# Six rearrangements in a fused two-block transformer kernel: filler matmuls and direct products at the head, rounding moved between engines, weight units split and reordered

## The diff under test

Six things change. (1) At the head, unit 5 of `ada_w` is multiplied by TensorE (`direct(5)`) and no longer by VectorE; the filler calls go from 13 to more than 30, one of them after each half of a direct product and one after each of the eight feature sums; the reciprocal comes after the product of unit 4. (2) The weights of the projection of p become two units of 512 columns instead of one of 1024. (3) The 128-column unit of the MLA down projection comes last of four instead of third. (4) In the dilated mixer the rounded copies `dqr` are made by VectorE from `dqk` and no longer by ScalarE. (5) There, ScalarE evicts the next pair's first tile before it evicts the turned values (`v_out`). (6) The second feed-forward layer of the first block has two filler calls at its end instead of nine.

```diff
--- before.py
+++ after.py
@@ -51,7 +51,7 @@
     ffn = []
     for n in FF_PARTS:
         ffn += [("ffn_in", DC, 256)] * n + [("ffn_out", n, 128)] * DC
-    mlp = [("ple", 2, 1024)] + [("gate", DC, 256)] * 4
+    mlp = [("ple", 2, 512)] * 2 + [("gate", DC, 256)] * 4
     for n in FF2_PARTS:
         mlp += [("mlp_in", DC, 256)] * (n // 2) + [("mlp_out", n, 128)] * DC
     plan += ffn
@@ -59,7 +59,7 @@
     plan += [("att_out", 4, 512)] * 2 + ffn
     plan += [("hy_in", DC, 256)] * 2 + [("hy_in", DC, 128)] + [("hy_in", DC, 256)] * 6
     plan += [("hy_out", DC, 256)] * 4 + mlp
-    plan += [("mla_down", DC, 256)] * 2 + [("mla_down", DC, 128), ("mla_down", DC, 256)]
+    plan += [("mla_down", DC, 256)] * 3 + [("mla_down", DC, 128)]
     for _ in range(4):
         plan += [("mla_q", 4, 384), ("mla_kv", 2, 512)]
     plan += [("mla_out", DC, 256)] * 4 + mlp
@@ -578,7 +578,7 @@
                 sp.wait_ge(s.wlo_ok, n.up(s.wlo_ok))
                 unit(u % 2, offs[u], size)
 
-            n.up(s.ada_acc, 5)
+            n.up(s.ada_acc, 4)
 
             def ring(k):
 
@@ -885,21 +885,27 @@
                             at = c * 256 + f * P
                             mm = pe.matmul(B5[:, 2 * k + f:2 * k + f + 1], ada_first[k][:, at:at + P],
                                            silu_c[:, c:c + 1], start=(c == 0), stop=(c == DC - 1))
+                        keep_busy(1, LB[3])
                     return mm
 
                 ada_sum(0, 0, acc_first)
+                keep_busy(2, LB[3])
+                direct(2)
                 keep_busy(1, LB[3])
-                direct(2)
                 ada_sum(1, 2, acc_first)
+                keep_busy(2, LB[3])
                 ada_sum(0, 6, acc_first)
+                keep_busy(1, LB[3])
                 for c in range(DC):
                     feature_sum(c)
+                    keep_busy(1, LB[3])
+                direct(5)
                 ada_sum(1, 8, acc_first)
-                keep_busy(4, LB[3])
-                ada_sum(0, 10, acc_first)
-                root_rows(1)
+                keep_busy(2, LB[3])
+                root_rows(2)
                 direct(7).then_inc(s.ada_read, 1)
-                ada_sum(1, 12, acc_first)
+                keep_busy(2, LB[3])
+                ada_sum(0, 12, acc_first)
                 keep_busy(6, LB[3])
 
             def hgrn_mixer():
@@ -1358,12 +1364,12 @@
                 base = n.at(s.p_ok)
                 n.up(s.p_ok, 2)
                 for k in range(DC):
-                    if k == 0:
+                    if k % 4 == 0:
                         pe.wait_ge(s.wlo_ok, n.up(s.wlo_ok))
                     bank_free()
                     for c in range(2):
                         pe.wait_ge(s.p_ok, base + c + 1)
-                        at, slot = c * D + k * P, st.u % 2
+                        at, slot = c * 512 + (k % 4) * P, (st.u + k // 4) % 2
                         mm = three(LB[(st.tile + k) % 4][:, :], whi[:, slot, at:at + P], wlo[:, slot, at:at + P],
                                    *hidden(14 + c), c == 0, c == 1)
                     mm.then_inc(s.mm, 1)
@@ -1373,7 +1379,7 @@
                     elif k == 1:
                         pe.wait_ge(s.rr_ok, n.up(s.rr_ok))
                         spread_rows(B7, r_rows[:, :]).then_inc(s.rr_mm, 1)
-                st.u, st.tile = st.u + 1, st.tile + DC
+                st.u, st.tile = st.u + 2, st.tile + DC
 
             def sparse_mixer():
                 switch(s.ev_a)
@@ -1533,7 +1539,7 @@
                         lin(8, hidden, s.y_ok, layer_sums)
                         layer_rows()
 
-            def ffn(sums=None, fill=2):
+            def ffn(sums=None):
                 switch(s.ev_d)
                 lin_loop(FF_PARTS[0], hin, s.h_ok, sums and sums(0))
                 switch(s.ev_a)
@@ -1547,7 +1553,7 @@
                         ada_sum(t // 2, 44 + t - 1, acc_ffn)
 
                 lin(8, hidden, s.y_ok, after)
-                root_rows(fill)
+                root_rows(2)
 
             pe.wait_ge(s.ready, 1)
             pe.wait_ge(s.ones_in, 16)
@@ -1568,7 +1574,7 @@
             if stop > 3:
                 norm_sums()
                 root_rows(4)
-                ffn(None, 9)
+                ffn()
             if stop > 4:
                 pe.wait_ge(s.late_in, 32)
                 sparse_mixer()
@@ -1867,20 +1873,10 @@
                     if t % 2:
                         split_next()
                     dst = dqk[:, 6 * (p % 2) + k, :] if k < 6 else dvf[:, k - 6, :]
-                    if k in (4, 5) or p == 0 and k < 4:
-                        to = dqr[:, k, :]
-                        act.activation(blocks4(to) if k > 1 else to, mod4(bank[:, :]) if k > 1 else bank[:, :], ACT.Copy)\
-                            .then_inc(s.dqr_ok, 1)
                     if k in (0, 1, 6):
                         act.activation(dst, bank[:, :], ACT.Copy).then_inc(s.tile_ev, 1)
                     else:
                         act.activation(blocks4(dst), mod4(bank[:, :]), ACT.Copy).then_inc(s.tile_ev, 1)
-
-                def rounded(p):
-
-                    for k in range(4):
-                        act.wait_ge(s.tile_ev, 9 * p + k + 1)
-                        act.activation(dqr[:, k, :], dqk[:, 6 * (p % 2) + k, :], ACT.Copy).then_inc(s.dqr_ok, 1)
 
                 def next_out(p, k):
                     if p < 3:
@@ -1920,8 +1916,8 @@
                     tile_out(9 * p + 8)
                     act.wait_ge(s.nm_mm, 2 * p + 1)
                     act.activation(tns, LB[2][0:2, :], ACT.Copy).then_inc(s.tns_ok, 1)
+                    next_out(p, 0)
                     v_out(p)
-                    next_out(p, 0)
                     exps(p, 0)
                     exps(p, 1)
                     next_out(p, 1)
@@ -1935,7 +1931,6 @@
                     copy_o(p, 1)
                     if p < 3:
                         bias_high(p + 1)
-                        rounded(p + 1)
                     for k in (4, 5, 6):
                         next_out(p, k)
                 out_tiles(2, 4)
@@ -1965,7 +1960,7 @@
 
                 def projected_out(k):
                     act.wait_ge(s.mm, n.up(s.mm))
-                    if k == DC - 1:
+                    if k % 4 == 3:
                         split_next()
                     act.activation(projected[:, k, :], LB[(tile[0] + k) % 4][:, :], ACT.Copy).then_inc(s.ev_a, 1)
                     n.up(s.ev_a)
@@ -2064,9 +2059,8 @@
                 z_squares(2, lambda c: vec("ln1_b", c), True, True)
 
             def mla_mixer():
-                read(2, 2, ACT.Copy, lambda k: m[:, k, :])
+                read(3, 2, ACT.Copy, lambda k: m[:, k, :])
                 read(1, 1, ACT.Copy, lambda k: krr)
-                read(1, 2, ACT.Copy, lambda k: m[:, 4 + k, :])
                 load_root()
                 act.wait_ge(s.ev_a, n.at(s.ev_a) + 4)
                 for c in range(6):
@@ -2568,6 +2562,12 @@
                     v.tensor_tensor(blo[:, :, :], braw[:, :, :], bhi[:, :, :].bitcast(F32), ALU.subtract)\
                         .then_inc(s.blo_ok, 1)
 
+                def rounded(p, which):
+
+                    for i in which:
+                        v.wait_ge(s.tile_ev, 9 * p + i + 1)
+                        v.tensor_copy(dqr[:, i, :], dqk[:, 6 * (p % 2) + i, :]).then_inc(s.dqr_ok, 1)
+
                 def row_max(p):
 
                     for r in range(4):
@@ -2583,6 +2583,7 @@
                                     .then_inc(s.row_max, 1)
 
                 bias_low(0)
+                rounded(0, range(6))
                 tns = vec("poolw", 0, T)[0:2, :]
                 o_, l_ = sq[:, 0, :], sq[:, 1, :]
                 for p in range(4):
@@ -2601,11 +2602,14 @@
                         near = LB[2] if p == 3 and h else B6
                         chain(v.tensor_tensor(o_[up, :], near[up, :], tmp[up, h, :], ALU.add))
                         v.tensor_tensor(l_[up, :], near[low, :], tmp[low, h, :], ALU.add).then_inc(s.o_rd, 1)
+                    if p < 3:
+                        rounded(p + 1, range(5))
                     v.wait_ge(s.o_rd, 2 * p + 2)
                     chain(v.reciprocal(l_, l_))
                     chain(v.tensor_tensor(o_, o_, l_, ALU.mult))
                     split_chunk(o_, hidden(p), s.y_ok)
                     if p < 3:
+                        rounded(p + 1, (5,))
                         bias_low(p + 1)
                 v.wait_ge(s.y_ok, n.at(s.y_ok))
                 skip(8)
@@ -2857,11 +2861,11 @@
             v.memset(small[:, 28:29], 0.0).then_inc(s.sa_free, 2)
             v.memset(small[:, 29:30], 0.0).then_inc(s.ada_mm, 2)
             v.wait_ge(s.silu_ok, 1)
-            for i, k in enumerate((0, 1, 3, 4, 5, 6)):
+            for i, k in enumerate((0, 1, 3, 4, 6)):
                 ada_products(ada_first[k], ada_first_in[k], i, B6, acc_first)
-                if k == 5:
+                if k == 4:
                     recip()
```

(7 more changed lines are left out.)

## What the kernel has to compute

```python
def reference(x, c, ada_w, ada_b, norm_pre, ..., mla_w_out_2):
    x = first_block(x, c, ada_w, ada_b, ...)      # hybrid mixer, ffn, dilated attention, ffn
    return second_block(x, p_2, ln1_g_2, ...)     # hybrid mixer, mlp, MLA, mlp

def second_block(x, p, ...):
    for i in range(DEPTH):                        # DEPTH = 2
        if i % 2 == 0:
            m = hybrid_mixer(x, ...)
        else:
            m = mla_mixer(x, w_down, ...)
        h = layer_norm(DN_ALPHA * x + m, ln1_g[i], ln1_b[i])
        f = jnp.square(jax.nn.relu(h @ mlp_w1[i])) @ mlp_w2[i]
        e = jax.nn.sigmoid(h @ ple_w_gate[i]) * (p[i] @ ple_w_proj[i])
        x = layer_norm(DN_ALPHA * h + f + e, ln2_g[i], ln2_b[i])
    return x

def mla_mixer(x, w_down, q_norm, kv_norm, w_uq, w_ukv, w_out):
    down = x @ w_down                             # 1024 x (512 + 256 + 32)
    cq, ckv, kr = jnp.split(down, [MLA_Q_LORA, MLA_Q_LORA + MLA_KV_LORA], axis=-1)
    ...
```

## Baseline

| | |
|---|---|
| time, median of 3 | 2843.91 us (2842.01 to 2844.4) |
| profiled execution, its own time | 2842.01 us |
| its span in the profile | 2840.2 us |
| TensorE matmul busy | 2741.8 us (97%) |
| VectorE, ScalarE, GpSimd busy | 1159.1, 925.4, 924.1 us (41%, 33%, 33%) |
| mean granted TensorE clock | 0.991 |
| DMA | 271.37 MB, mean 96 GB/s |

### Profiler output for the unedited kernel

The page is one execution under the profiler, slowest core; times in us unless marked ns, Lnnn a source line. Parts: engine busy times, 40 slices in busy tenths (PEclk is TensorE's granted clock), DMA queues, the critical chain, the costliest instruction groups (busy, mean ns, idle before and its releaser), DMA issues.

```text
span 2840.2 us, 35915 instructions
## 1 busy us (share of the span) xinstructions
PE 2741.8 (97%) x14066; PEld 2229.6 (79%) x14066; DVE 1159.1 (41%) x1873; ACT 925.4 (33%) x1266; POOL 924.1 (33%) x221
## 2 busy tenths in 40 slices
PE   8998999999999989999999899999998999999997
PEld 7887688887688867888876778888876777888886
DVE  6556354153422224101249733714423562461542
ACT  3353422222333333222243524212224542421222
POOL 2220244443323213444333114444432112444441
PEclk9999999999999999999999999999999999999999
DMA  7521244443222211223222012223221111222221
GB/s 299 202 95 60 102 177 144 152 162 119 77 75 67 72 55 62 93 96 104 80 91 75 30 53 89 103 89 104 89 82 43 47 45 52 93 100 96 97 95 54
DMA packets 44169, 271.37 MB, mean 96 GB/s; under 512 B 5087, under 2 KB 8695, under 8 KB 15896
## 3 DMA queue, kind: packets, MB, share of 16 engines
q1 hardware_dynamic: 40032, 266.23, 26.6%
q10 hardware_dynamic: 4024, 3.54, 0.6%
HBM read 267.62 MB, written 2.13 MB: 95 GB/s over the span
## 4 chain that ended last, share of the span: by engine, by line
PE 68%; issue 23%; POOL 4%; DVE 3%; ACT 1%; POOLq 0%; DVEq 0%; ACTq 0%
PE lin L690 19%; PE lin L692 19%; PE lin L691 19%; POOL wlo L655 4%; PE lin L1121 2%; PE bank L1141 2%; PE bank L824 1%; PE bank L1133 1%; PE lin L832 1%; PE bank L849 1%; PE bank L1418 0%; PE bank L1295 0%; DVE tmp L2646 0%; PE bank L1275 0%; PE bank L1108 0%
## 5 line engine op out<-in xcount | busy, mean ns | idle before, releaser
L655 POOL TENSOR_TENSOR wlo<-raw,whi 128x2048 fp32r<-128x2048 f32 (+3 forms) x213 | 923.7, 4336 | 1876.9 <-ACT whi L1591 1876.9
L690 PE MATMUL lin<-hhi,whi 128*128 128x512 f32 x1976 | 781.3, 395 | 11.4 <-DVE hlo L2233 4.2
L692 PE MATMUL lin<-hhi,wlo 128*128 128x512 f32 x1976 | 770.7, 390 | 0.0
L691 PE MATMUL lin<-hlo,whi 128*128 128x512 f32 x1976 | 770.1, 390 | 0.0
L1591 ACT ACTIVATE whi<-raw 128x2048 fp32r<-128x2048 f32 (+3 forms) x213 | 384.1, 1803 | 948.5 <-PE lin L692 913.0
L690 PEld LDWEIGHTS lin<-hhi,whi 128*128 128x128 f32 x1976 | 371.6, 188 | 101.2 <-issue 10.9
L690 PE MATMUL lin<-ghi,whi 128*128 128x512 f32 x1120 | 442.8, 395 | 2.0 <-DVE sq L2603 1.2
L691 PE MATMUL lin<-glo,whi 128*128 128x512 f32 x1120 | 436.6, 390 | 0.0
L692 PE MATMUL lin<-ghi,wlo 128*128 128x512 f32 x1120 | 436.1, 389 | 0.0
L692 PEld LDWEIGHTS lin<-hhi,wlo 128*128 128x128 f32 x1976 | 371.3, 188 | 78.8
L691 PEld LDWEIGHTS lin<-hlo,whi 128*128 128x128 f32 x1976 | 371.7, 188 | 75.1 <-issue 1.2
(11 more groups left out here) (425 smaller groups left out, 2755.1 us busy)
## 6 DMA issues: line engine op xcount, KB each, us to landing
raw<-in_w SPq DMA_DIRECT2D x171, 1024.0 KB, 4.9
adw_a<-in_ada SPq DMA_DIRECT2D x30, 1024.0 KB, 5.0
adw_b<-in_ada SPq DMA_DIRECT2D x18, 1024.0 KB, 6.5
raw<-in_w SPq DMA_DIRECT2D x20, 768.0 KB, 4.3
raw<-in_w SPq DMA_DIRECT2D x16, 640.0 KB, 3.9
raw<-in_w SPq DMA_DIRECT2D x6, 512.0 KB, 3.4
x<-in_x SPq DMA_DIRECT2D x1, 2048.0 KB, 16.8
out<-x SPq DMA_DIRECT2D x8, 256.0 KB, 2.0
```

Source lines behind the costliest of these rows:

```text
L655: nc.gpsimd.tensor_tensor(wlo[:, slot, 0:size], raw[:, slot, 0:size], whi[:, slot, 0:size].bitcast(F32), ALU.subtract).then_inc(s.wlo_ok, 1)
L690: pe.matmul(dst, lh, rh, start=first, stop=False)
L691: pe.matmul(dst, lh, rl, start=False, stop=False)
L692: return pe.matmul(dst, ll, rh, start=False, stop=last)
```

## Expected

The prediction took TensorE as the bound where the change acts, at the head through its own queue. Its terms 10 + 3.5 + 3.4 + 1.5 = 18 us gave 2862 us, range 2851 to 2869 us.

## Measured

New time over old: 1.0124, so slower.

| | before | changed |
|---|---|---|
| time, median | 2842.96 us (2841.99 to 2844.4, 4 runs) | 2878.16 us (2873.62 to 2882.54, 4 runs) |
| ratio to before | | 1.0124, 95% interval 1.0102 to 1.0145 |
| profiled execution, own time | 2842.01 us | 2882.44 us |
| span in the profile | 2840.2 us | 2880.6 us |
| TensorE matmul busy | 2741.8 us | 2767.3 us |

The change made the kernel 35 us slower (1.24%). The forecast direction held, but the time lies outside the range of 2851 to 2869 us.

A forecast was written before the change was run, and what follows sets the result against it.

The forecast's parts named there:

- the rounding on VectorE: Dilated mixer: the roundings moved from ScalarE to VectorE wait for nothing critical, counted as 0.
- The head: Head of the program: third direct product and about 20 fillers delay the last modulation sum on TensorE's queue, 10 us more.
- the discount of 9 us: Head: 10 us counted instead of the full 4 + 15, as some fillers fill gaps and speed may return sooner.
- The weights of the p projection in two units: Projection halves: first gate unit split only after the fourth projected tile, low part 1.7 us late, twice: 3.4 us.
- The MLA down projection: MLA down: the fourth unit's 1.23 us wait goes, but a full third unit comes about 2.7 us late: 1.5 us more.
- The eviction of the turned values: Dilated mixer: it now stands behind the next tile's eviction and a weight split, delaying column scores 1.8 us twice: 3.5 us.
- The dropped fillers: Feed-forward stage: dropping seven filler calls costs nothing, counted as 0.

## Afterwards

### Why the prediction was right in direction and wrong in size

The prediction was 2862 us, 18 us slower, with a range up to 2869; the time was 2878.16, slower by 35 us.

**Where the time went.** Between the two profiled executions, 40.4 us apart, the head of the program took 13.65 us more, the rounding on VectorE 12 us, the p projection in two units 7.5 us, the evictions in the dilated mixer and what followed them 5.3 us, the MLA down projection 1.95 us. The head was the largest term, and most of it was foretold; the rounding was the largest that was not.

**The main cause it missed: the rounding on VectorE was counted as free.** The prediction said that the roundings which move from ScalarE to VectorE wait for nothing critical, and put them at 0. But a float32 copy from SBUF to SBUF on VectorE did not proceed beside a GpSimd subtraction: six of the 24 copies started within 0.5 us of the start of one and took 4.4 us instead of 0.42. In two of the four pairs of the dilated mixer this was the last copy of the pair; in the other two it was the last but one, which held up a reciprocal and, behind that, the last copy. Each time TensorE waited 1.6 to 1.7 us (6.6 us in all). Behind three of those waits the granted clock was below full speed (0.79 over 8 us in one, with matmuls at the 1.2 GHz level), which added most of another 5.4 us. Together that was 12 us of the 40.4 us between the profiled executions. With the rounding given back to ScalarE the kernel took 2868.2 us; with it left on VectorE but made by a reduction, 0.68 us beside GpSimd as well, it took 2869.2 us. By the Trainium skill ("SBUF — State Buffer", section "SBUF: two separate sides") VectorE's two-port operations and GpSimd share one pair of ports, "an exclusive lock, not a bandwidth split", held for the whole instruction; the trace agrees, since a copy that started 0.44 us after GpSimd's 4.58 us ended 0.29 us behind it. The trace before could have told: in the mlp, squares of 128x512 that started 0.44 us after a GpSimd subtraction took 4.7 us, and others of the same line, with none beside them, 0.69 us.

**The head: right bound, term too small.** The prediction read that TensorE's own queue, not VectorE, ends the head. For the third direct product and the fillers together it counted 10 us instead of the full 19. The last modulation sum came 14.6 us later and the first weight product 13.65 us later, so the discount of 9 us should have been 4 to 5. VectorE was done 10 us ahead of that sum. Undoing the head alone gave 2867.0 us, 11.2 us less. The discount for fillers that bring the pace back was not wrong in kind: with four fewer fillers than the kernel before and none of the added ones, all three direct products stayed at 6.8 to 7.0 us; with the added ones the last two took 3.7 us each. But the fillers cost more than they returned: without them the sum ended at 47.4 us instead of 53.7. The kernel then took 2873.1 us, which is within the scatter of the changed kernel. The head's end also varies from run to run: the same code ended at 53.8, 54.1, 54.2 and 58.2 us in four profiled executions.

**The weights of the p projection in two units: right wait, clock left out.** It was foretold that the first gate unit would be split too late and cost 1.7 us twice. The wait did grow from 1.2 to 3.1 us the first time and to 2.9 the second. But behind each of them matmuls followed every 0.43 us instead of 0.23 for some microseconds, so the two places together added 7.5 us by the spans, not 3.4. With one unit again the kernel took 2873.6 us; the stretch behind the dilated mixer became 6.4 us shorter, though the times alone are within the scatter.

**The MLA down projection: the wait right, the clock left out, the sum near.** With the narrow unit last, a full one stands ahead of the wait. A wait of 1.23 us became one of 2.56 us at another unit, 1.3 us more where 1.5 was counted. The granted clock of 0.78 over 7.7 us behind it is worth 1.7 us (0.22 x 7.7). The stretch still grew by only 1.95 us, since the pair of units ahead of the wait ended 0.9 us earlier after the norm's reciprocal (28.7 us against 29.6). There the kernel before had a drop of its own, 0.88 over 10 us, and the changed kernel had none. So part of this sum came out near by luck.

**The eviction of the turned values: right.** ScalarE now evicts the next pair's first tile, and in two of three pairs splits a weight unit, before it evicts the turned values that the column scores need. 3.5 us were counted for it; TensorE waited 3.3 us, in the two pairs with a split. This was read from the trace; no run undid it alone. With the rounding given back to ScalarE that part of the mixer was still 5.3 us longer than before: these 3.3 us, and 1.7 us at the lower clock behind a wait of 2.3 us that the kernel before also has, where the clock stayed full.

**The dropped fillers: the sum right, by two effects that cancel.** Over the stretch 0.1 us was added where 0 was counted. The kernel before lost 1.7 us to the lower clock there while it spread the norm rows (2.08 us) and ran its fillers. The changed kernel spread them in 1.16 us at the full clock, but then TensorE waited 2.9 us for its first input, and its next matmuls lost 1.7 us to the lower clock. The prediction named neither.

**The range was too narrow.** Outside the head its terms held idle time alone. Of the ten new or longer waits on TensorE of 1.6 us or more, seven were followed by matmuls at the lower clock in the profiled execution (these are three of four for the rounded copies, none of two for the turned values, both gates, the MLA unit, the input behind the dropped fillers), and each of the seven lost 1.7 or 3.4 us by the granted clock, often as much as the wait. By the Trainium skill ("TensorE: Matmul & The Clock Gate", "What's actually happening") the default state is the throttled one and activity releases it. The trace agrees in part: it shows both levels, 0.43 and 0.23 us per 512-column matmul, and the lower one behind idle time, but three waits of 1.7 us were followed by no drop.

### What to carry to other kernels

Before an elementwise operation is moved to an idle VectorE, look at what GpSimd does at that moment, and compare least and most durations of VectorE's lines in the trace: a spread from 0.68 to 4.7 us for one shape was a collision here, and another operation (here a reduction, slower alone) can avoid it. Follow the delay through VectorE's queue: a slow operation also makes the next ones late. Allow for a new wait on TensorE the wait and possibly as much again in slower matmuls behind it. Fillers on an engine whose queue already ends a stage lengthen that stage, less what they bring back: here 24 more calls brought the pace back and still left the sum 6.3 us later.

### What the runs showed of the hardware

- A float32 copy of 128x512 on VectorE took 0.42 us alone and up to 4.46 us beside a GpSimd subtraction of 128x2048; a reduction over an axis of one element took 0.67 to 0.69 us in all 24 cases.
- The same direct product of 32 small matmuls took 6.8 us at the start of the changed kernel's head (two halves of 3.41 us) and 3.7 us later in it (two halves of 1.84 us). The profile lists the granted clock as full in both places, so the pace there is read from the durations and not from the clock.
- Seven of ten waits of 1.6 to 3.1 us on a busy TensorE were followed by matmuls at the lower level, 0.43 instead of 0.23 us each; three of 1.7 us were not.
